# A decoder trunk layer on eight cores: a new order of work in the first block

### Which function is being tuned?

```python
def mixer_layer(x, ctx_a, ctx_b, mk, mv, g_norm, w_in, w_conv_a, b_conv_a,
                w_conv_b, b_conv_b, ln_g, ln_b, w_out):
    h = rmsnorm(x, g_norm)
    proj = h @ w_in
    ...
    bg_a, cg_a, v_a, z_a, a_b, g_b, z_b, q_x, z_x = parts
    conv_a, new_ctx_a = causal_dwconv(ctx_a, cg_a * v_a, w_conv_a, b_conv_a)   # 3 taps
    out_a = bg_a * conv_a * jax.nn.silu(z_a)
    u_b = a_b * jax.nn.sigmoid(g_b)
    conv_b, new_ctx_b = causal_dwconv(ctx_b, u_b, w_conv_b, b_conv_b)          # 31 taps
    out_b = jax.nn.silu(layernorm(conv_b, ln_g, ln_b)) * jax.nn.silu(z_b)
    out_x = cross_attn(q, mk, mv) * jax.nn.silu(z_x)
    mixed = jnp.concatenate([out_a, out_b, out_x], axis=-1)
    return x + mixed @ w_out, new_ctx_a, new_ctx_b
```

### What was edited?

In the first block the work is put in another order on all five engines. TensorE transposes the fourth prompt tile between two projections, the sample's tile right after the first gate projection `zx`, and computes the sample's first three banks and the memory's transposes ahead of `zb`. ScalarE squares the sample's and memory's tiles at other places and does the sample's gates (`front_s`) ahead of `gate_b`. VectorE scales two prompt tiles before it copies two, and scales the sample's and memory's tiles ahead of the casts of chunks 9 and 10. GpSimd prepares the three tap weights first, makes the roots of sample and memory around the last write of u, and issues the copies of u into `u4` behind them, after the wait for chunk 13. SyncE loads chunks 8 and 9 ahead of the sample's and memory's rows.

```diff
--- before.py
+++ after.py
@@ -593,7 +593,7 @@
                     i = pe.matmul(p[:, jx * 32:(jx + 1) * 32], lhsT=om[:, jx * 128:(jx + 1) * 128], rhs=cst[:, C_SEL:C_SEL + 32], start=True, stop=True)
                 fills(i, "s_o", g)
 
-            for t in range(4):
+            for t in range(3):
                 transposes("p", 0, t)
             for b in range(4):
                 g0 = GROUP.get(b)
@@ -601,6 +601,7 @@
                 if b == 0:
 
                     project(b, "gb", 0, slice(0, 256))
+                    transposes("p", 0, 3)
                     project(b, "ab", 0, slice(0, 256))
                     on.wait_ge(d_idf, 16)
                     on.wait_ge(d_cst, 16)
@@ -622,22 +623,22 @@
                 if b == 1:
                     conv_s()
                 project(b, "zx", 0)
+                if b == 0:
+                    transposes("s", 0, 0)
                 project(b, "zx", 1)
                 if b == 0:
-                    transposes("s", 0, 0)
+                    for key, chunks in S_BANKS[:3]:
+                        project_s(key, chunks)
+                    transposes("m", 0, 0)
+                    transposes("m", 0, 1)
                 if b == 1:
                     ln_stats_s()
                 project(b, "zb", 0)
-                if b == 0:
-                    transposes("m", 0, 0)
                 project(b, "zb", 1)
                 if b == 1:
                     ln_spread_s()
                 project(b, "zb", 2)
                 if b == 0:
-                    transposes("m", 0, 1)
-                    for key, chunks in S_BANKS[:3]:
-                        project_s(key, chunks)
                     memory_kv()
                 if g0 is not None:
                     scores_s(g0)
@@ -900,21 +901,25 @@
                 if b:
                     for k in nxt[:2]:
                         square_x(*k)
+                if b == 0:
+                    square_x(*PREP[4])
                 copy_q(b, 0)
                 copy_q(b, 1)
                 if b == 0:
-                    for k in PREP[4:7]:
-                        square_x(*k)
+                    square_x(*PREP[5])
                 if b == 1:
                     conv_out_s()
                 gate_x(b, 0)
+                if b == 0:
+                    square_x(*PREP[6])
                 gate_x(b, 1)
+                if b == 0:
+                    front_s()
                 for j in range(3):
                     gate_b(b, j)
                 if b == 1:
                     ln_silu_s()
                 if b == 0:
-                    front_s()
                     square_x(*nxt[0])
                     memory_out()
                     square_x(*nxt[1])
@@ -1211,18 +1216,18 @@
             dve.memset(cvh[:], 0.0)
             on.wait_ge(d_idf, 16)
             dve.tensor_copy(out=idb[:], in_=idf[:]).then_inc(v_idb, 1)
-            for t in range(4):
+            for t in (0, 2):
                 scale_x("p", 0, t)
-                if t:
-                    copy_h("p", 0, t - 1)
-            copy_h("p", 0, 3)
+                scale_x("p", 0, t + 1)
+                copy_h("p", 0, t)
+                copy_h("p", 0, t + 1)
             cast_w(6)
             for b in range(4):
                 g0 = GROUP.get(b)
                 nxt = NEXT[b]
                 for j in range(3):
                     glu(b, j)
-                    if b == 0:
+                    if b == 0 and j < 2:
                         cast_w(7 + j)
                     if j == 1 and b - 1 in GROUP:
                         attn_out_s(GROUP[b - 1] + 1)
@@ -1230,18 +1235,19 @@
                     out_resid(S, 0)
                     out_norm(S, 0)
                 if b == 0:
+                    scale_x("s", 0, 0)
+                    cast_w(9)
+                    copy_h("s", 0, 0)
+                    scale_x("m", 0, 0)
+                    scale_x("m", 0, 1)
                     cast_w(10)
-                    scale_x("s", 0, 0)
+                    copy_h("m", 0, 0)
                     cast_w(11)
-                    scale_x("m", 0, 0)
+                    copy_h("m", 0, 1)
                     cast_w(12)
-                    copy_h("s", 0, 0)
-                    scale_x("m", 0, 1)
                     cast_w(13)
-                    copy_h("m", 0, 0)
+                    glu_s()
                     cast_w(14)
-                    copy_h("m", 0, 1)
-                    glu_s()
                     cast_w(15)
                     cast_w(16)
                     for mt in range(2):
@@ -1389,19 +1395,23 @@
             for t in range(4):
                 rsqrt_x("p", 0, t)
             on.wait_ge(d_zero, 16)
+            on.wait_ge(v_ht, 4)
+            for j in range(3):
+                taps(j)
             for b in range(4):
                 g0 = GROUP.get(b)
                 nxt = NEXT[b]
                 if b == 0:
-                    for j in range(3):
-                        u_out(pool, on, 0, j)
-                        taps(j)
+                    u_out(pool, on, 0, 0)
+                    u_out(pool, on, 0, 1)
+                    rsqrt_x(*PREP[4])
+                    u_out(pool, on, 0, 2)
+                    for k in PREP[5:7]:
+                        rsqrt_x(*k)
                     pool.dma_start(out=ubuf_s, in_=scb[:, :, :], max_dma_last_dim=4096).then_inc(d_scb, 16)
+
+                    on.wait_ge(*w_loaded(13))
                     u_in(pool, on, 0)
-                    for k in PREP[4:7]:
-                        rsqrt_x(*k)
-
-                    on.wait_ge(*w_loaded(13))
                     for i in range(3):
                         load_wa(i)
                     pool.dma_start(out=wout[:], in_=w_out[:, :, :], max_dma_last_dim=4096).then_inc(d_wout, 16)
@@ -1478,9 +1488,11 @@
             for i in range(8):
                 load_w(i)
             load_x("s", 0, 0)
+            load_w(8)
+            load_w(9)
             load_x("m", 0, 0)
             load_x("m", 0, 1)
-            for i in range(8, 17):
+            for i in range(10, 17):
                 load_w(i)
             sp.dma_start(out=cvh_s[:], in_=sca[:, :, :]).then_inc(d_sca, 16)
             for k in NEXT[0][:2]:
```

### What did one profiled run look like?

How to read it: one execution, slowest core, us unless ns; L and a number is a source line. 1 busy time by engine, 2 the same in 40 slices (tenths; PEclk the granted TensorE clock), 3 DMA queues, 4 the chain that set the end, 5 groups by cost and what they waited for, 6 DMA issues and landing times.

```text
span 375.8 us, 7265 instructions; the slowest of 8 cores (369.5 to 375.8 us)
## 1 busy us (share of the span) xinstructions
PE 319.8 (85%) x2365; PEld 162.8 (43%) x2400; DVE 240.2 (64%) x466; ACT 163.0 (43%) x350; POOL 64.1 (17%) x124
## 2 busy tenths in 40 slices
PE   0497277978998999999997999999979999989992
PEld 0363036434457445445453444445534444444440
DVE  0632274267999673279999732589996621688974
ACT  3554024298232234498252334793242323961331
POOL 3215870001210111001200221003002101001021
PEclk9999859889999999999999999999999999999998
DMA  6999999999959559696500278993001559600014
GB/s 182 281 329 308 260 255 209 166 207 208 143 119 231 166 118 320 142 247 213 135 35 0 105 144 185 221 292 62 0 3 56 183 143 241 222 3 0 2 54 169
DMA packets 26484, 59.75 MB, mean 159 GB/s; under 512 B 3280, under 2 KB 12128, under 8 KB 26432
## 3 DMA queue, kind: packets, MB, share of 16 engines
q1 hardware_dynamic: 19728, 46.07, 41.0%
q0 software_dynamic: 5856, 12.52, 20.6%
q10 hardware_dynamic: 864, 0.69, 0.7%
HBM read 57.38 MB, written 12.34 MB: 186 GB/s over the span
## 4 chain that ended last, share of the span: by engine, by line
PE 46%; DVE 23%; issue 13%; DMA 9%; ACT 3%; POOL 2%; SPq 1%; DVEq 1%; ACTq 1%; POOLq 0%
PE pb L417 23%; PE pb L505 12%; DMA stg<-w_in 7%; PE pb L430 3%; DVE acc L1062 3%; DVE hT L983 2%; DVE sza L1067 2%; DMA ud<-ubuf 2%; DVE p L1023 2%; DVE cb L1050 2%; DVE acc L1058 1%; DVE u L1101 1%; PE pb L517 1%; DVE yy L1095 1%; DVE u L1107 1%
## 5 line engine op out<-in xcount | busy, mean ns | idle before, releaser
L417 PE MATMUL pb<-hT,win 128*128 128x512 bf16 (+1 forms) x788 | 179.3, 381 | 6.6 <-DVE win L989 4.0
L417 PEld LDWEIGHTS pb<-hT,win 128*128 128x128 bf16 x816 | 78.9, 100 | 96.0 <-issue 13.9
L505 PE MATMUL pb<-wout,u 128*128 128x512 bf16 x249 | 56.6, 379 | 6.6 <-DVE u L1071 3.5
L816 ACT ACTIVATE yq<-stg 128x1024 bf16<-128x1024 f32 x17 | 18.0, 1057 | 57.8 <-DVE stg L1124 57.8
L505 PEld LDWEIGHTS pb<-wout,u 128*128 128x128 bf16 x256 | 24.7, 98 | 36.5 <-issue 9.4
L785 ACT ACTIVATE p<-pb,nmx 128x256 bf16<-128x256 f32 x64 | 30.0, 509 | 3.3 <-DVE nmx L1014 3.3
L1014 DVE TENSOR_REDUCE nmx<-pb 128x2 f32<-128x512 f32 x32 | 20.6, 685 | 14.7 <-PE pb L441 14.6
L1124 DVE TENSOR_TENSOR stg<-stg,pb 128x512 f32<-128x512 f32 x34 | 22.9, 684 | 11.2 <-PE pb L505 10.6
L1115 DVE SCALAR_TENSOR_TENSOR stg<-stg,rs,gfin 128x1024 f32<-128x1024 f32 (+1 forms) x18 | 21.9, 1223 | 10.8 <-POOL rs L1347 10.8
L404 PE MATMUL pb<-idb,xh 128*128 128x128 bf16 x136 | 12.1, 240 | 19.2 <-DVE xh L963 19.2
L1344 POOL TENSOR_SCALAR rs<-ss 128x1 f32<-128x1 f32 x17 | 5.0, 296 | 123.6 <-ACT yq L816 123.6
(11 more groups left out here) (147 smaller groups left out, 395.7 us busy)
## 6 DMA issues: line engine op xcount, KB each, us to landing
stg<-xp SPq DMA_DIRECT2D x16, 512.0 KB, 12.9
yp<-stg SPq DMA_DIRECT2D x15, 512.0 KB, 2.8
xpr<-xp SPq DMA_DIRECT2D x14, 512.0 KB, 9.0
stg<-w_in SPq DMA_DIRECT2D x13, 512.0 KB, 13.7
u<-ud SPq DMA_DIRECT2D x27, 135.0 KB, 4.6
win<-w_in POOLq DMA_DIRECT2D x3, 1024.0 KB, 27.8
stg<-w_mem SPq DMA_DIRECT2D x4, 512.0 KB, 11.8
wout<-w_out POOLq DMA_DIRECT2D x1, 2048.0 KB, 49.9
```

The lines of the kernel that those rows point to most:

```text
L417: i = pe.matmul(p[:, cols], lhsT=win[:, c, k, :], rhs=hT[b % 2][:, k, cols], start=(k == 0), stop=(k == 7))
L505: i = pe.matmul(banks[t, half][:], lhsT=o[:, k, t * 128:(t + 1) * 128], rhs=wout[:, k, half * 512:(half + 1) * 512], start=(k == 0), stop= ...
L816: act.activation(out=yq[2], in_=x_res((b, t))[0], func=AF.Square, accum_out=ss2[:, n % 4:n % 4 + 1]).then_inc(c_sq2, 1)
```

### How fast was the old version?

| what | value |
|---|---|
| median of three runs | 377.44 us |
| the profiled execution's time | 377.41 us |
| its span, slowest core (all cores) | 375.8 us (369.5 to 375.8) |
| TensorE matmul busy | 319.8 us (85%) |
| VectorE busy | 240.2 us (64%) |
| ScalarE busy | 163.0 us (43%) |
| GpSimd busy | 64.1 us (17%) |
| chain that ended last | TensorE 46%, VectorE 23%, issue 13%, DMA 9% |
| granted TensorE clock, mean of the slowest core | 0.973 |

### Faster or slower?

Slower: a run takes 0.78% more time than it did.

The change made the kernel slightly slower: 380.75 us (median of 9) against 377.1 us (median of 9) before, a ratio of 1.0078 with a 95% interval of 1.0056 to 1.0101, about 2.9 us. I had forecast 369.3 us.

What follows compares the result with a forecast made beforehand. TensorE was taken as the bound, stopped by the chain to the sample's normalised tile. Gross 11 to 14 us, less 2 to 3 us and 1 to 3 us, gave net about 8 us: 369.3 us, range 364.5 to 375 us.

Steps and rivals of the forecast that it cites:

- the roots come out from behind the twelve copies of u: First block, TensorE's wait for the sample's scaled rows: earlier GpSimd roots remove it nearly whole, 7 to 8 us.
- the 2.4 us ahead of the second gate projection: First block, TensorE's wait at 39.62 us: weight chunks loaded ahead and the sample's banks moved up should shorten it.
- with less idling the clock gives back 2 to 4 us: First block, around the idle stretch: granted clock was 0.75; less TensorE idling returns an estimated 2 to 4 us.
- 2 to 3 us of the gain are given back ahead of memory's projections: First block: tenth chunk's cast, now behind memory rows' scaling, delays the last memory weight's slot; 2 to 3 us lost.
- the full DMA list costs 1 to 3 us, at the output weights: End of first block: output weights land at about 105.8 us, residual rows and sample's keys start after; 1 to 3 us lost.
- The strongest way to the other side: First block's end set by full DMA list, VectorE's queue held by roots; gain vanishes, 379 us; no separate chance given.
- later blocks keep the gain: Blocks after the first, bound by TensorE, should keep the net gain of about 8 us.

Runs made afterwards that it cites:

- the first four experiments: Changed kernel with substitute chunks in block 0 (0.9893), load ahead of u copies (1.0006), copies ahead of chunk 13's wait (1.011), one more VectorE wait (1.0024); ratios to before.
- the last two: Changed kernel with the sample's writes held until chunks 13 to 16 landed (1.0125), and the changed kernel as it is (1.01); ratios to the kernel before.

### Why was the prediction wrong?

**The cause.** From 10 to 100 us the DMA engines work without a gap (busy share 0.94 or more), and the order of the work on the compute engines did not make them finish sooner. The last memory weight landed at 53.1 us after the change and at 52.6 us before, weight chunks 13 to 16 at 75.6 and 72.6 us, the output weights at 104.7 us in both (means of the eight cores, as all moments here unless said). The change lets TensorE get to block 0's scores 4.2 us sooner (65.7 instead of 69.9 us). There it needs chunks 13 to 16, which before had landed just in time: at 72.6 us for a projection at 74.6 us, and three of eight cores already showed a wait of 0.2 to 1.8 us for them. After the change they landed 3.0 us later, though their load was issued 0.3 us sooner. TensorE waited 5.7 us (3.6 to 7.3), and the eight matmuls behind that took 3.57 us instead of 1.89 us on six of eight cores, since the clock had fallen. In one run block 0 did the four projections with chunks already in SBUF (so their results are of other columns), and nothing else was changed. It was 1.1% faster than the kernel before the change, where the change alone is 0.8 to 1.0% slower, and block 0's output projection came 5.8 us sooner. That shows the landing as the cause of the lost head start.

**What the clock took.** The change moved the idle time in front of matmuls that had run at full clock. The 16 of memory's projections took 3.6 us on seven of eight cores before, and 5.2 to 6.5 us on all eight after; that turned a head start of 6.3 us there into 4.2 us at the scores. Summed over the trace's clock records, TensorE worked at half clock for 4.7 us ahead of memory's projections before and for 0.0 us after, but for 1.2 us before and 9.4 us after from there to block 0's output projection. Eight matmuls take 3.57 us at half clock and 1.89 us at full, so half of such time is loss, and I estimate that the clock gave back 2.3 us and then took 4.1 us. TensorE's idle time fell by 3.1 us ahead of memory's projections and grew by 3.8 us behind them. Together that is 5.4 us of the 6.3 us won up to memory's projections, and 7.9 us for the 7.6 us lost from there to block 0's output projection. So in this second stretch the clock cost as much as the waits.

**Why they landed later.** The bytes that a core's DMA engines had moved when the chunks landed, over the time of the landing, come to 244 to 254 GB/s in all kernels. The kernels ran on three chips: A is that of the result, B that of the first four experiments, C that of the last two.

| kernel | chip | MB in front | landed, us | GB/s |
|---|---|---|---|---|
| before | A | 18.47 | 72.6 | 254 |
| the change | A | 19.16 | 75.6 | 254 |
| the change with one more wait on VectorE | B | 19.25 | 78.6 | 245 |
| copies of u issued ahead of the wait for chunk 13 | B | 19.34 | 79.2 | 244 |
| this load issued ahead of the copies of u | B | 16.64 | 65.5 | 254 |
| the change | C | 19.39 | 79.0 | 245 |
| sample's writes and next rows held back | C | 18.15 | 73.5 | 247 |

For engines that never idle this near constancy is no proof by itself: bytes moved and time go together whatever the cause. The proof is in the pairs on one chip. With the sample's writes and the next block's rows held back the chunks landed 5.5 us sooner, with 1.24 MB less in front. With the load put ahead of the copies of u, and so issued 7.2 us sooner, they landed 13.1 us sooner, with 2.61 MB less. With the load issued 5.1 us sooner, but behind the same copies of u, they landed 0.6 us later, with 0.09 MB more. So what stood in front set the landing here, and an earlier issue alone did not move it.

What is done sooner also asks for its transfers sooner. The sample's writes of u and of its state (0.65 MB), which were issued from 62.5 us on the profiled core before, are issued from 54.1 us after the change. The writes of the memory's keys are issued from 65.2 instead of 69.5 us, and the next block's third row tile at 68.2 instead of 72.4 us. GpSimd's queue, in which the load stands behind the twelve copies of u, was late already at these: the last copy landed 3.0 us later (65.7 instead of 62.7 us), and the load 9.9 us behind it in both kernels. The difference in front of the load is 0.69 MB. In the two pairs above a MB less was worth 4.4 and 5.0 us, so I estimate 3.1 to 3.5 us for it, which covers the 3.0 us measured. How these 3.0 us divide among the single transfers no run shows. The Trainium skill ("DMA: Bandwidth & Descriptors", section "Issuing engines are not separate DMA queues") says that transfers started by the scalar, sync and gpsimd engines run on the same 16 DMA engines and interleave. These runs agree: with transfers of SyncE held back, the load that GpSimd had issued at the same time landed 5.5 us sooner.

**Point by point.**

- That the roots come out from behind the twelve copies of u, and 7 to 8 us of TensorE's waiting goes, was right as a mechanism. The wait of 7.9 us went whole, and the 2.4 us ahead of the second gate projection went too; the sample's transposes started at 34.65 us instead of 49.43 us. But most of this idle time came back ahead of memory's projections.
- That with less idling the clock gives back 2 to 4 us was wrong in sum. It gave back an estimated 2.3 us up to memory's projections and took 4.1 us behind them (above). On the profiled cores the clock was granted at 0.75 and 0.74 from 40 to 60 us before, and at 0.50 from 50 to 60 us and 0.67 from 70 to 80 us after: the idle time had moved, and the low clock went with it. The mean granted clock of the eight cores fell from 0.978 to 0.965.
- That 2 to 3 us of the gain are given back ahead of memory's projections, since a late cast of chunk 10 frees the slot for the last memory weight late, was too small by far, and for another reason. TensorE waited 9.4 us there, against 2.0 us. On the profiled core VectorE waited 7.5 us of that for the load of the sample's convolution state, in front of the casts of the last three memory weights. This load had landed at 51.2 us before and landed at 52.4 us after. The cast of chunk 10 did its part too, but a small one: the last memory weight was issued 1.1 us later and landed at 53.1 instead of 52.6 us. Its cast takes 1.2 us, so even without the state in front of the casts memory's projections could not have started before 54.3 us, an estimate, against 57.4 us measured. Still, memory's projections started 6.3 us sooner than before.
- That the full DMA list costs 1 to 3 us, at the output weights, is the step that failed. The list was named and the number was read (share 1.01), but I looked for the collision only at the output weights, at 106 us. I never set the landing of the weight chunks against the time of their user. That nearest user of the list, the projection by chunk 13 at 74.6 us, had 2.0 us of room on the mean and none on three cores, and the head start was 4.2 us. I also took for granted that a landing stays where it is, and this one moved 3.0 us back. The output weights were not the limit: they landed at 104.7 us in both kernels, and the projection that uses them started at 117.6 us.
- The strongest way to the other side was that the DMA list, and not GpSimd, sets the end of the first block, while VectorE's queue is held up by the roots of sample and memory; at 379 us. The first half is near to what happened: a transfer took the head start, though in the middle of the block and not at its end. The second half is not: on the profiled core VectorE waited 2.8 us in all for these roots. The time is close (380.75 us). I gave it too little chance.
- That later blocks keep the gain: there was none to keep, and the last stretch lost 1.4 us of its own. The reordering left VectorE's stream one record shorter. Pauses of 0.4 us every 128 records then fell behind waits, where they show; one of them lengthened TensorE's wait in block 2's output projection from 1.73 to 2.08 us, and on six of eight cores half-clock matmuls followed (16 in 5.3 us or more, instead of 4.2). With one already met wait put back at the start of VectorE's stream the pauses went, and the stretch from there to the end took 100.67 us. Three runs with the pauses on the same chip took 101.4 to 101.5 us, so 0.7 to 0.9 us of the 1.4 us came again. The rest fits the clock, which fell at that place on at most two of eight cores in five further profiled executions. In the timed runs that gain was too small to be told from the noise.

So of the 2.6 us between the mean spans of the two profiled executions, 1.3 us are there at block 0's output projection, from the late chunks and the clock, less the head start, and 1.4 us are the pause and the clock behind it (blocks 1 and 2 gave back 0.1 us).

### What carries over to other kernels?

When the DMA share is at 1.0 over a whole stretch, look at every transfer that somebody is about to need, and at what stands in front of it. Here the same load, issued 5.1 us sooner behind the same transfers, landed no sooner; put 12 transfers further ahead it landed 13.1 us sooner, and those transfers were then waited for. A reordering that speeds up the engines pulls their own loads and writes to the front of that list. So take the smallest room between a landing and its user, on all cores, as the most that a head start can be counted on for. Ask too which matmuls the idle time will stand in front of once it has moved, since those run at the lower clock. And a change in one block's order can shift a long instruction stream by one; look in the unchanged blocks for gaps that nothing explains before the whole difference is put down to the edit.

### What did the runs show of the hardware?

- VectorE paused for about 0.4 us at every 128th of its records in the trace, visibly so only where the record before was a wait (records 315, 443, 571, 699, 827 of 942). With one record more in front none of the pauses was visible, and the work ran on through these places, perhaps because the instruction in flight hid them. The Trainium skill ("Runtime: NRT & Kernel Launch", section "Instruction fetch mechanics") says that instructions are refilled in blocks of 256, at a cost that is mostly hidden. That a fetch is behind these pauses no run here shows, and their distance of 128 records is not the page's 256.
- A wait of TensorE of 2.0 to 2.1 us inside dense work could bring the clock down. In block 2's output projection, over six profiled executions with this wait, the next 16 matmuls took 5.2 us or more on 13 of 48 cores (six of these in the first execution) and about 4.2 us on the others. Behind a wait of 1.7 us, over two executions, it was 2 of 16 cores. So the length of the wait alone doesn't decide it.
- The landing of GpSimd's load of chunks 13 to 16 followed the landing of the last copy of u ahead of it in the same queue, and not its own issue. It came 9.9 to 10.8 us behind that in six kernels, whether the two had been issued 5.8 us apart (before the change) or 0.5 us (the other five). With transfers of SyncE held back it came 6.6 us behind.
